# Expert feed-forward in tiles of 512 columns with nine one-piece load places

**Trace summary.** How to read it: one execution, slowest core, us unless ns; L and a number is a source line. 1 busy time by engine, 2 the same in 40 slices (tenths; PEclk the granted TensorE clock), 3 DMA queues, 4 the chain that set the end, 5 groups by cost and what they waited for, 6 DMA issues and landing times.

```text
span 1412.1 us, 22279 instructions
## 1 busy us (share of the span) xinstructions
PE 1369.5 (97%) x8309; PEld 1162.6 (82%) x8309; DVE 1073.7 (76%) x1227; ACT 855.1 (61%) x969; POOL 89.5 (6%) x126
## 2 busy tenths in 40 slices
PE   7999999999999998999999999999999999999995
PEld 7887788899998986778888888888888888888884
DVE  4477766755555743698888898899889888888987
ACT  4654544444443446367777777767777777777772
POOL 1353021000000003000000000000000000000000
PEclk9999999999999999999999999999999999999998
DMA  9530015766643420679899999999999999999991
GB/s 304 161 125 31 2 32 157 230 214 190 187 157 120 150 90 1 225 271 366 295 366 366 321 366 368 319 367 346 339 368 320 366 366 322 366 366 322 367 368 64
DMA packets 293713, 355.20 MB, mean 252 GB/s; under 512 B 7117, under 2 KB 266251, under 8 KB 293643
## 3 DMA queue, kind: packets, MB, share of 16 engines
q1 hardware_dynamic: 293642, 354.25, 75.1%
HBM read 353.17 MB, written 1.05 MB: 251 GB/s over the span
## 4 chain that ended last, share of the span: by engine, by line
PE 55%; DVE 1%; issue 0%; ACT 0%; DVEq 0%
PE banks L758 54%; PE banks L1462 1%; DVE bn L2304 0%; DVE x_tok L2322 0%; DVE x_tok L2557 0%; DVE x_tok L2327 0%; PE banks L1420 0%; DVE out_lo L2480 0%; ACT out_hi L1900 0%; DVE exp_ht_lo L1986 0%; DVE exp_h L2514 0%; ACT exp_ht_hi L1517 0%; DVE mean_var L2311 0%; DVE variance_eps L2313 0%; DVEq L2549 0%
## 5 line engine op out<-in xcount | busy, mean ns | idle before, releaser
L2410 DVE TENSOR_TENSOR exp_w_lo<-raw,exp_w_hi 128x2048 fp32r<-128x2048 f32 x264 | 599.8, 2290 | 64.7 <-ACT exp_w_hi L1517 62.2
L1517 ACT ACTIVATE exp_w_hi<-raw 128x2048 fp32r<-128x2048 f32 x264 | 499.2, 1913 | 18.4 <-PE banks L758 18.4
L758 PE MATMUL banks<-exp_w_hi,gathered_hi 128*128 128x512 f32 x704 | 283.0, 402 | 0.0
L758 PE MATMUL banks<-exp_w_hi,gathered_lo 128*128 128x512 f32 x704 | 275.4, 391 | 0.0
L758 PE MATMUL banks<-exp_w_lo,gathered_hi 128*128 128x512 f32 x704 | 274.2, 389 | 0.0
L1981 DVE TENSOR_TENSOR w_lo<-raw,w_hi 128x1024 fp32r<-128x1024 f32 x132 | 157.5, 1228 | 55.1 <-ACT w_hi L1517 54.6
L758 PEld LDWEIGHTS banks<-exp_w_hi,gathered_lo 128*128 128x128 f32 x704 | 132.1, 188 | 29.1
L758 PE MATMUL banks<-w_hi,operand_hi 128*128 128x256 f32 x528 | 150.3, 285 | 3.3 <-DVE x_tok L2297 1.7
L758 PEld LDWEIGHTS banks<-exp_w_lo,gathered_hi 128*128 128x128 f32 x704 | 132.6, 188 | 25.1
L758 PEld LDWEIGHTS banks<-exp_w_hi,gathered_hi 128*128 128x128 f32 x704 | 132.2, 188 | 24.9
L1517 ACT ACTIVATE w_hi<-raw 128x1024 fp32r<-128x1024 f32 x132 | 133.4, 1054 | 24.8 <-PE banks L758 19.6
(11 more groups left out here) (344 smaller groups left out, 1914.2 us busy)
## 6 DMA issues: line engine op xcount, KB each, us to landing
raw<-in_exp_gate_up SPq DMA_DIRECT2D x176, 1024.0 KB, 9.9
raw<-in_exp_down SPq DMA_DIRECT2D x88, 1024.0 KB, 11.8
raw<-in_ffn_gate_up SPq DMA_DIRECT2D x44, 512.0 KB, 5.3
raw<-in_a_w_in_first SPq DMA_DIRECT2D x11, 1024.0 KB, 5.5
raw<-in_ffn_down SPq DMA_DIRECT2D x22, 512.0 KB, 6.5
raw<-in_w_o SPq DMA_DIRECT2D x8, 1024.0 KB, 5.2
raw<-in_w_kv_shared SPq DMA_DIRECT2D x6, 1024.0 KB, 5.0
raw<-in_mem_kv SPq DMA_DIRECT2D x4, 1024.0 KB, 10.1
```

Source lines behind the costliest of these rows:

```text
L758: return nc.tensor.matmul(out, lhsT, rhs, start=start, stop=stop, skip_group_check=True)
L1517: return nc.scalar.activation(out, in_, ACT.Copy)
L2410: v.tensor_tensor(MWL[:, RING_AT[r], :], RAW[:, at:at + MPIECE], MWH[:, RING_AT[r], :].bitcast(F32), ALU.subtract).then_inc(lo_done, 1)
```

**Starting point.**

| what | before |
|---|---|
| time, median of 3 runs | 1413.56 us (1413.25 to 2772.82) |
| the profiled execution's own time | 1414.15 us |
| its span in the profile | 1412.1 us |
| TensorE busy | 1369.5 us, 97% |
| VectorE busy | 1073.7 us, 76% |
| ScalarE busy | 855.1 us, 61% |
| transfers, mean over the span | 252 GB/s |
| from 700 to 1400 us: transfers, mean | 342 GB/s |
| the 176 + 88 expert loads, 1024 KB each, from issue to landing | 9.9 and 11.8 us (median) |
| split of expert weights on VectorE (264 pieces) | 599.8 us, 2290 ns each |
| split of expert weights on ScalarE (264 pieces) | 499.2 us, 1913 ns each |

**Task.**

```python
def swiglu(x, w_gate_up, w_down):
    gate, up = jnp.split(x @ w_gate_up, 2, axis=-1)
    return (jax.nn.silu(gate) * up) @ w_down

def moe_swiglu(x, w_router, w_gate_up, w_down):
    logits = _f32(x @ w_router)
    top_logits, top_idx = lax.top_k(logits, TOP_K)
    top_w = jax.nn.softmax(top_logits, axis=-1)
    combine = jnp.sum(jax.nn.one_hot(top_idx, N_EXPERTS, dtype=jnp.float32) * top_w[..., None], axis=-2).astype(x.dtype)
    y = jnp.zeros_like(x)
    for e in range(N_EXPERTS):
        y = y + combine[..., e:e + 1] * swiglu(x, w_gate_up[e], w_down[e])
    return y
```

**Patch.** A tile has 512 feed-forward columns (five of 512 and a last one of 256). Gate and up are separate products, each in a bank of its own and from pieces of its own; on TensorE the order within a tile is gate, transposes of the tile before, up, down of the tile before. Every piece is loaded by itself into one of nine places in turn; gate and up come in rows of 2048 bytes (1024 in the last tile). The transposed tile has one buffer and one bank in place of two. plan_ring takes the number of places as an argument. The addition of the last pass's output (out_hi, out_lo, scatter) moves to the front of a pass. The diff, with its smaller parts left out:

```diff
-MW = 256
-MT = FF // MW
-MPIECE = 4 * 2 * MW
+MW = 512
+MT = -(-FF // MW)
+WIDTH = [min(MW, FF - MW * m) for m in range(MT)]
+MPIECE = 4 * MW
 MPIECES = 4
-MSLOT = 3 * MPIECE
-MSLOTS = 3
+MRAWS = 9
...
     pieces = []
-    for j in range(MT):
-        pieces += [(j, 0), (j, 1)]
-        if j >= 1:
-            pieces.append((j - 1, 2))
-    return pieces + [(MT - 1, 2)]
-
-
-MOE_SLOT = [j % MSLOTS for j in range(MT)]
-
-
-def plan_ring(n):
+    for m in range(MT + 1):
+        if m < MT:
+            halves = WIDTH[m] * KT // MPIECE
+            pieces += [(m, part, pc) for part in ("gate", "up") for pc in range(halves)]
+        if m:
+            pieces += [(m - 1, "down", pc) for pc in range(WIDTH[m - 1] * D // (P * MPIECE))]
+    return pieces
...
-        EHH = mh("exp_ht_hi", [P, 2, MW], F32R)
-        EHL = mh("exp_ht_lo", [P, 2, MW], F32R)
-        mw = Region(base + 4 * MSLOTS * MSLOT + 8192, base + 4 * (SLOTS * SLOT + 2 * PIECES * PIECE))
+        EHH = mh("exp_ht_hi", [P, MW], F32R)
+        EHL = mh("exp_ht_lo", [P, MW], F32R)
+        mw = Region(base + 4 * MRAWS * MPIECE + 8192, base + 4 * (SLOTS * SLOT + 2 * PIECES * PIECE))
...
+        RING_AT, RING_BEFORE = plan_ring(PP, MPIECES)
+        RAW_AT, RAW_BEFORE = plan_ring(PP, MRAWS)
+        RAW_USES = [RAW_AT.count(s) for s in range(MRAWS)]
+        PIECE_AT = {piece: r for r, piece in enumerate(pass_pieces)}
+        GATE_END = [max(PIECE_AT[q] for q in pass_pieces if q[:2] == (m, "gate")) for m in range(MT)]
+        UP_END = [max(PIECE_AT[q] for q in pass_pieces if q[:2] == (m, "up")) for m in range(MT)]
+
+        def expert_raw(r):
+            at = MPIECE * RAW_AT[r]
+            return RAW[:, at:at + MPIECE]
...
             def pass_loads(p, e):
                 w = exp_gate_up[0].rearrange("e (k p) (g c) -> e p k g c", p=P, g=2)
-                for m, part in pass_pieces:
-                    if part == 1:
-                        continue
-
-                    at, split_pieces = (GU_AT, 2) if part == 0 else (DOWN_AT, 1)
-                    s = MOE_SLOT[m]
-                    before = [x for x in range(m) if MOE_SLOT[x] == s]
-                    if before:
-                        sp.wait_ge(lo_done, NF + PP * p + at[before[-1]] + split_pieces)
+                for r, (m, part, pc) in enumerate(pass_pieces):
+                    sp.wait_ge(lo_done, PP * p + (NF + RAW_BEFORE[r] + 1))
+                    if part == "down":
+                        dst = expert_raw(r).rearrange("p (q d) -> p q d", q=2)
+                        at = MW * m + 2 * P * pc
+                        src = exp_down[0][e, at:at + 2 * P, :].rearrange("(q p) d -> p q d", q=2)
                     else:
-                        last = max(x for x in range(MT) if MOE_SLOT[x] == s)
-                        sp.wait_ge(lo_done, NF + PP * (p - 1) + at[last] + split_pieces)
-                    off = MSLOT * s
-                    if part == 0:
-                        gu = RAW[:, off:off + 2 * MPIECE].rearrange("p (k g c) -> p k g c", k=KT, g=2)
-                        for g in range(2):
-                            sp.dma_start(gu[:, :, g, :], w[e, :, :, g, MW * m:MW * m + MW]).then_inc(raw_in[s], 16)
-                    else:
-                        dn = RAW[:, off + 2 * MPIECE:off + MSLOT].rearrange("p (q d) -> p q d", q=2)
-                        rows = exp_down[0][e, MW * m:MW * m + MW, :].rearrange("(q p) d -> p q d", q=2)
-                        sp.dma_start(dn, rows).then_inc(down_in[s], 16)
+                        dst = width_split(expert_raw(r), WIDTH[m])
+                        k = MPIECE // WIDTH[m]
+                        src = w[e, :, k * pc:k * pc + k, 0 if part == "gate" else 1, MW * m:MW * m + WIDTH[m]]
+                    sp.dma_start(dst, src).then_inc(expert_in[RAW_AT[r]], 16)
...
             def expert(p, final=False):
-                for j in range(MT + 1):
-                    if j < MT:
-
-                        pe.wait_ge(eh_ready, p * MT + (j - 1 + MOE_H0))
-                        if j == 0:
-                            pe.wait_ge(*ring_count(p - 1, 5))
-                            pe.wait_ge(*ring_count(p - 1, 7))
-                    for pc in range(2):
-                        if j < MT:
-                            r = GU_AT[j] + pc
-                            pe.wait_ge(lo_done, p * PP + (NF + r + 1))
-                            wh = MWH[:, RING_AT[r], :].rearrange("p (k c) -> p k c", k=4)
-                            wl = MWL[:, RING_AT[r], :].rearrange("p (k c) -> p k c", k=4)
-                            for kk in range(4):
-                                k = 4 * pc + kk
-                                last = product(bank[j % 2][:, :], XGH[:, k, :], XGL[:, k, :], wh[:, kk, :], wl[:, kk, :],
-                                               k == 0, k == KT - 1)
-                            last.then_inc(piece_used, 1)
-                        if pc == 0 and j:
-                            pe.wait_ge(eh_ready, p * MT + (j + MOE_H0))
-                            pe.wait_ge(eth_lo, p * MT + (j - 2 + MOE_H0))
-                            for q in range(2):
-                                last = nc.tensor.transpose(bank[4 + 3 * ((j - 1) % 2)][:, P * q:P * q + P],
-                                                           EH[:, P * q:P * q + P], ID[:, :])
-                            last.then_inc(et_ready, 1)
-                    if j == MT and not final:
-                        pe.wait_ge(disp_ready, p * 3 + 6)
-                        pe.wait_ge(cur_ready, p + 2)
-                        gather(p, (4, 5, 6, 7))
-                    if j in (1, 2):
-                        scatter(p, (0, 1) if j == 1 else (2, 3))
-                    if j:
-                        pe.wait_ge(eth_lo, p * MT + (j + MOE_H0))
-                        r = DOWN_AT[j - 1]
+                def projected(m, part, b):
+
+                    n = WIDTH[m]
+                    ks = MPIECE // n
+                    for pc in range(KT // ks):
+                        r = PIECE_AT[m, part, pc]
+                        pe.wait_ge(lo_done, p * PP + (NF + r + 1))
+                        wh, wl = width_split(MWH[:, RING_AT[r], :], n), width_split(MWL[:, RING_AT[r], :], n)
+                        for kk in range(ks):
+                            k = ks * pc + kk
+                            last = product(b[:, 0:n], XGH[:, k, :], XGL[:, k, :], wh[:, kk, :], wl[:, kk, :],
+                                           k == 0, k == KT - 1)
+                        last.then_inc(piece_used, 1)
+
+                def turned_h(m):
+
+                    pe.wait_ge(eh_ready, p * MT + (m + 1 + MOE_H0))
+                    for q in range(WIDTH[m] // P):
+                        last = nc.tensor.transpose(bank[4][:, P * q:P * q + P], EH[:, P * q:P * q + P], ID[:, :])
+                    last.then_inc(et_ready, 1)
+
+                def down(m):
+
+                    pe.wait_ge(eth_lo, p * MT + (m + 1))
+                    for pc in range(WIDTH[m] // (2 * P)):
+                        r = PIECE_AT[m, "down", pc]
                         pe.wait_ge(lo_done, p * PP + (NF + r + 1))
                         for half in range(2):
                             for q in range(2):
-                                cut = slice(P * q, P * q + P)
+                                own = slice(P * (2 * pc + q), P * (2 * pc + q) + P)
                                 n = slice(D * q + 512 * half, D * q + 512 * half + 512)
-                                done = product(bank[2 + half][:, :], EHH[:, (j - 1) % 2, cut], EHL[:, (j - 1) % 2, cut],
-                                               MWH[:, RING_AT[r], n], MWL[:, RING_AT[r], n],
-                                               j == 1 and q == 0, j == MT and q == 1)
-                            if half == 0 and j == MT and final:
+                                done = product(bank[2 + half][:, :], EHH[:, own], EHL[:, own], MWH[:, RING_AT[r], n],
+                                               MWL[:, RING_AT[r], n], m == 0 and pc == 0 and q == 0, m == MT - 1 and q == 1)
+                            if half == 0 and m == MT - 1 and final:
                                 done.then_inc(last_half, 1)
                         done.then_inc(piece_used, 1)
+
+                for m in range(MT):
+                    pe.wait_ge(es_ready, p * MT + (m + MOE_H0))
+                    if m == 0:
+                        pe.wait_ge(*ring_count(p - 1, 5))
+                        pe.wait_ge(*ring_count(p - 1, 7))
+                    projected(m, "gate", bank[0])
+                    if m:
+                        turned_h(m - 1)
+                    else:
+                        pe.wait_ge(eh_ready, p * MT + MOE_H0)
+                    if m < 2:
+                        scatter(p, (0, 1) if m == 0 else (2, 3))
+                    projected(m, "up", bank[1])
+                    if m:
+                        down(m - 1)
+                turned_h(MT - 1)
```

(156 more changed lines are left out.)

**After the run.** Change in run time: +1.8%.

The changed kernel takes 1438.47 us (median of 4 runs, 1437.64 to 1440.08) against 1413.40 us for the kernel before on the same chip: a ratio of 1.0183, 95% interval 1.0163 to 1.0203. It is slower by 25 us, clear of the noise; as the interval reaches from 1.0163 to 1.0203, it stays open whether that is more than 2%. One run of the kernel before took 2772.8 us; it counts in the median (1413.25 us without it) but not in the ratio.

What follows compares the result with a forecast made beforehand. The prediction took TensorE to bound the eight expert passes; 1.5 us of waits less 0.5 us saved made each pass 1 us longer, 8 us in all, giving 1420 us, with a range of 1408 to 1436 us.

Steps and rivals of the forecast that it cites:

- the sum of a pass: Each expert pass: 1.5 us lost to waits, 0.5 us saved, so 1 us longer; eight passes 8 us.
- The two waits in the sum: TensorE waiting about 1 us in the last tile and 0.5 us for out_lo, 1.5 us a pass.
- The bound: Eight expert passes: TensorE busy for all 97.60 us of a pass, so any new wait of it is paid in full.
- The wait in the last tile: Before the down product: ScalarE's silu, weight piece and copy, then VectorE, 3.7 us plus handoffs against 2.7; TensorE waits about 1 us.
- The wait for out_lo: Scatter of the last pass, now after the first gate product: out_lo may come 0.5 us late.
- The saving of 0.5 us a pass on transposes: Transposes of exp_h in 6 groups instead of 11, 0.1 us saved per group gone; 4 us in all.
- That 256-column products cost nothing: Last tile's gate and up: 48 products 0.11 us apart replace 24 at 0.22 us, at no cost.
- That nothing waits for the loads: Gate and up loads in longer rows buy nothing, since nothing waits for them.
- The slower end that the prediction named: With four split places the splitting engines fall 4 us behind in each pass: 1446 us; slower by over 2% had chance 0.08.

**Why the prediction was wrong.**

It forecast 1420 us in a range of 1408 to 1436 us, and the kernel took 1438.5 us.

The step that failed is the sum of a pass, 1.5 us of waits less 0.5 us saved, taken eight times alike: 1 us a pass, 8 us in all. A later pass grew by 2.44 us, and the first by 8.1 us. The two waits in the sum were sized nearly right, 1.36 us together. But the sum left out a third wait of 0.73 us and the slow start of the products behind each wait (0.3 us a pass), counted a saving that did not come, and priced the first pass like the others.

The bound was right: the expert passes run at TensorE's pace (before, it was busy in all 98.87 us of one), and every wait of TensorE shows in full. The main cause of the measured 25 us is the new order of work on the engines, which makes TensorE wait at three places in each of eight passes (0.40, 0.73 and 0.96 us in a later pass, 2.43 us with the slow restarts), and for 5.06 us in the first one, followed by 2.2 us at half the clock. It is shown by the kernel in which only the order was mended, with the scatter behind the up product and the transposed tile split first: it took 1414.4 us, and the kernel before beside it 1414.8 us.

- The wait in the last tile was forecast at about 1 us and measured 0.96 us. The prediction saw it as ScalarE's queue alone (silu, a weight piece, the copy). VectorE had three weight pieces and dispatch in front of its own part and started that 0.5 us after ScalarE's copy had ended, so both queues were late.
- The wait for out_lo, the low part of the last pass's output, ahead of its scatter was forecast at 0.5 us a pass. It was 0.40 us in seven passes. In the first pass it was 5.06 us, since VectorE had 3.3 us of routing work and three weight pieces in front of it, and the granted clock then fell to 0.50. The prediction took a later pass for all eight. With the scatter moved behind the up product the first pass took 101.6 us in place of 108.6 us.
- The wait ahead of the down product in the turn of tile 1, 0.73 us a pass, was not in the sum. There too a weight piece stands ahead of ScalarE's copy of the transposed tile, and this one waits 1.72 us for its place. By the plan of the ring and the trace the length of that comes from the places that the ring of split pieces skips, where a piece waits for the one three ahead of it in place of four (the skip was not tried by itself). With the transposed tile split first, it and the last tile's wait went, and a pass took 99.4 in place of 101.3 us.
- The saving of 0.5 us a pass on transposes did not come. It was estimated at 0.1 us for each group less, with the group's own time left at that of a pair. A group of four took 0.35 us, a pair 0.14 us, so the groups of a pass took 1.9 us in place of 1.5 us, which eats most of what fewer groups give.
- That 256-column products cost nothing was almost right: 48 of them took 5.8 us without the wait in them, 24 of 512 columns take 5.4 us. With the order mended all these small terms cancel, to 98.85 us a pass against 98.87 us.
- That nothing waits for the loads was right: with seven load places in place of nine the kernel took 1439.8 us.

The slower end that the prediction named, 1446 us with splitting engines that fall behind by 4 us a pass for want of split places, is nearer to the measured time than its forecast, but not for its reason. With the order mended and four split places kept, VectorE and ScalarE have 86.2 and 71.8 us of work in a pass of 98.84 us, and TensorE waits for neither in it. They had the right work in the wrong order.

**What to carry to other kernels.**

When tiles become wider, an engine that takes its work in order has more weight pieces to split between two handoffs, so an operation that the busiest engine waits for must be put ahead of any work that can wait, above all ahead of work that is itself still waiting for a free buffer. Price a change of order in the first pass and the narrow last tile by themselves: in the first pass other work stands in the queues, in the last tile TensorE has less work to bridge a wait with, and a whole tile of a later pass says nothing of either. When a kernel becomes slower with no more work on any engine, look for gaps in the start-to-start steps of the bound engine before blaming the tile size or the loads.

**What was not expected of the hardware.**

- A wait of 5 us in otherwise full work brought TensorE's granted clock from 1.00 to 0.50, and it stayed there for the first 5 us of work behind the wait, at a cost of 2.2 us. Waits of 1.1 us before and up to 0.96 us after left it at 1.00.
- Four transposes of 128x128 in a row took 0.35 us, 88 ns each, and a pair took 0.14 us, 70 ns each, so a longer group was not cheaper for each transpose.
- Gate and up loads of 1 MB in rows of 2048 bytes, each issued by itself, landed 7.3 us after issue against 9.9 us before in rows of 1024 bytes, and the passes gained nothing from it. Row length and issue changed together here, and no run parts them.
